# Depthwise convolution without GpSimd: four tiles on VectorE, four on TensorE, both begun on the first half of the GLU rows

## The chip, the cores and the metric
The program runs on all eight cores of one Trainium2 chip. The metric is the device time in microseconds of the slowest core. Each core computes 64 of the 512 prompt tokens (with the tokens ahead of them that the causal convolutions reach back to) and one of the eight sample sequences: M = 106 token rows per core in the stretch that the change touches.

## What is computed
One inference step of a two-layer trunk: an RWKV-7 layer, then a Conformer-convolution layer, each followed by a gated ConvFFN. The change is in the Conformer module of the second layer. Cut to it:

```python
def _conformer_conv(x, buf, w_in, b_in, dw_w, dw_b, ln_w, ln_b, w_out, b_out):
    C = x.shape[-1]                                        # 1024
    h = x @ w_in + b_in
    h = h[..., :C] * jax.nn.sigmoid(h[..., C:])            # GLU
    h, new_buf = _causal_dwconv(h, buf, dw_w, dw_b)        # depthwise, width 31
    h = jax.nn.silu(_layernorm(h, ln_w, ln_b, LN_EPS))
    return h @ w_out + b_out, new_buf
```

All data is fp32. Afterwards come a sandwich norm and the second ConvFFN.

## The kernel before
Every engine has its own hand-written instruction list, and semaphores tie them together; nothing is reordered by a tool. The kernel goes through four stages: the RWKV projections, its chunked scan, the first ConvFFN, the Conformer module with the second ConvFFN. Weights are streamed from HBM by SyncE in pieces of 1 MB through nine slots; a piece is issued when the piece nine before it has been used (L504).

The Conformer module works as follows. TensorE makes four up-projections n = 0 to 3 of 512 columns each (`up(NB + n)`), into PSUM banks 3, 0, 1, 2: n = 0 and 2 are the value columns of the first and the second half of the channels, n = 1 and 3 their gate columns. Some weight halves are split in two parts by ScalarE (L1410, `round_weights`) and VectorE (L1827, L1831, `low_weights`) first. VectorE turns each bank into scaled and biased rows (L1928, `glu_rows`), token-major. ScalarE takes the sigmoid of a half's gate columns (L1503), VectorE multiplies (L1935, `glu_ready`), TensorE transposes four 128-channel tiles of the half (L1100, `glu_turned`), and ScalarE copies them to `gcm` (L1507, `gcm_ready`), where each of the eight channel tiles has 30 history columns and 106 new ones. In the kernel before, all four up-projections stand in TensorE's list ahead of both groups of transposes, and both sigmoids and both copies follow one another.

The depthwise convolution is then 31 taps for each of eight tiles, three ways at once:
- TensorE, tiles 0 to 3: a tap is a matmul with a diagonal matrix of its weights (L1109). ScalarE makes the 124 diagonals (L1487, `diagonal`) in a ring of 56; the first 48 are made before the sigmoids and the rest behind the copies. ScalarE then evacuates each tile with its bias (L1512).
- VectorE, tiles 4 to 6: a tap is a multiply-add into `cvo` (first taps L1945, the others L1948), the three tiles in turn, each tap waiting for the former one of its own tile.
- GpSimd, tile 7: a multiply (L2055) and an add (L2061) for each tap.

When all have ended, TensorE makes the mean over channels (L1121, eight matmuls with a constant matrix), VectorE subtracts it, ScalarE squares, TensorE makes the variance (L1125), and so on to the output projection (L1011, pieces c0 to c3). `keep_warm` (L1003) are matmuls without a use.

An fp32 matmul stands in the profile as two MATMUL records.

Of the kernel before, what the change touches and what calls it, by code (L numbers as in the profile page):

```python
# [19 lines left out]
P = 128  # L20
# [51 lines left out]
DIAG_TILES = 4  # L72
DIAGS = DIAG_TILES * CW
DIAGS_BETWEEN = 8
POOL_TILE = KT - 1
# [116 lines left out]
def build(nc, a, out):  # L192
    with ExitStack() as ctx:
# [209 lines left out]
        def even_wide(name):  # L403
# [7 lines left out]
                 "r_copied", "chunk_full", "hi_first", "hi_second", "hi_used", "lo_first", "lo_second", "boot_ready", "h_ready", "wam_ready", "rinv_ready", "t_read", "heads_ready", "ks_done", "xk_hi", "xk_read", "xk_lo", "wk_hi", "wk_lo", "u_used", "first_row_in", "z_last", "h_hi", "h_lo", "diag_ready", "diag_used", "diag_done", "conv_diag", "conv_pool", "pool_conv", "pool_tap", "v_done", "r_done", "g_done", "newest_ready",  # L411
# [181 lines left out]
        def _(pe):  # L593
# [511 lines left out]
            for k in range(DIAG_TILES):  # L1105
                pe.wait_ge(sm["gcm_ready"], k // 4 + 1)
                for w in range(CW):
                    pe.wait_ge(sm["diag_ready"], k * CW + w + 1)
                    ins = pe.matmul(ps[:, 512 * k:512 * k + M], diag(k * CW + w), gcm[:, k, w:w + M], start=w == 0, stop=w == CW - 1)  # L1109
                    if w < CW - 1:  # L1110
                        ins.then_inc(sm["diag_used"], 1)
                ins.then_inc(sm["diag_done"], 1)
# [6 lines left out]
            pe.wait_ge(sm["gcm_ready"], 2)  # L1119
# [16 lines left out]
        def _(act):  # L1136
# [341 lines left out]
            def diagonal(i):  # L1478
                k, w = i // CW, i % CW
# [7 lines left out]
                f(diag(i), ident, ACT.Copy, scale=pcol("dww", w * KT + k)).then_inc(sm["diag_ready"], 1)  # L1487
# [5 lines left out]
            for n in range(1, 4):  # L1493
                for i in range(2):
                    round_weights(NB + n, i)
                for i in range(DIAGS_BETWEEN * (n - 1), DIAGS_BETWEEN * n):
                    diagonal(i)
            for i in range(DIAGS_BETWEEN * 3, len(diag_at)):
                diagonal(i)

            for z in range(2):
                act.wait_ge(sm["glu_rows"], 2 * z + 2)
                f(gg[0:M, 512 * z:512 * z + 512], gg[0:M, 512 * z:512 * z + 512], ACT.Sigmoid).then_inc(sm["sig_ready"], 1)  # L1503
            for z in range(2):
# [5 lines left out]
            for k in range(DIAG_TILES):  # L1510
                act.wait_ge(sm["diag_done"], k + 1)
                f(cvo[:, k, :], ps[:, 512 * k:512 * k + M], ACT.Identity, bias=pcol("dwb", k)).then_inc(sm["conv_diag"], 1)  # L1512
# [18 lines left out]
        def _(dve):  # L1531
# [387 lines left out]
            for z in range(2):  # L1919
                for j, dst in enumerate((ga, gg)):  # L1920
                    n = 2 * z + j
                    if n + 1 < 4:
                        low_weights(NB + n + 1)
                    if n == 0:

                        dve.wait_ge(sm["ffn_out"], 16 * 2)
                    dve.wait_ge(sm["up_ready"], NB + n + 1)
                    v.scalar_tensor_tensor(dst[0:M, 512 * z:512 * z + 512], up_bank(NB + n), stat[0:M, 9:10],  # L1928
                                           rows[0:M, 5 + j, 512 * z:512 * z + 512], ALU.mult, ALU.add).then_inc(sm["glu_rows"], 1)
                    dve.wait_ge(sm["glu_rows"], n + 1)  # L1930
                    dve.sem_inc(sm["up_taken"], 1)
            for z in range(2):
                dve.wait_ge(sm["sig_ready"], z + 1)
                c = slice(512 * z, 512 * z + 512)
# [5 lines left out]
            last = {}  # L1940
            for w in range(CW):
                for k in range(DIAG_TILES, POOL_TILE):
                    src, tap = gcm[:, k, w:w + M], pcol("dww", w * KT + k)
                    if w == 0:
                        ins = v.tensor_scalar(cvo[:, k, :], src, tap, pcol("dwb", k), ALU.mult, ALU.add)  # L1945
                    else:
                        after(last[k])
                        ins = v.scalar_tensor_tensor(cvo[:, k, :], src, tap, cvo[:, k, :], ALU.mult, ALU.add)  # L1948
                    last[k] = seq(ins)
# [6 lines left out]
            dve.wait_ge(sm["conv_diag"], DIAG_TILES)  # L1956
            dve.wait_ge(sm["conv_pool"], 1)
# [13 lines left out]
        def _(pool):  # L1971
# [73 lines left out]
            for l in range(2):  # L2045
                if l:
                    pool.wait_ge(sm["hist_in"], 32)
                    pool.wait_ge(sm["gcm_ready"], 2)
                    dst = cvo[:, POOL_TILE, :]
                    for w in range(CW + 1):  # L2050
                        if w < CW:

                            if w >= 2:
                                pool.wait_ge(sm["pool_conv"], w - 1)
                            p.tensor_tensor(csq[:, w % 2, :], gcm[:, POOL_TILE, w:w + M], pcol("dww", w * KT + POOL_TILE).to_broadcast([P, M]), ALU.mult).then_inc(sm["pool_tap"], 1)  # L2055
                        if w:
                            pool.wait_ge(sm["pool_tap"], w)
                            if w > 1:
                                pool.wait_ge(sm["pool_conv"], w - 1)
                            onto = dst if w > 1 else pcol("dwb", POOL_TILE).to_broadcast([P, M])  # L2060
                            p.tensor_tensor(dst, onto, csq[:, (w - 1) % 2, :], ALU.add).then_inc(sm["pool_conv"], 1)  # L2061
                    pool.wait_ge(sm["pool_conv"], CW)
                    pool.sem_inc(sm["conv_pool"], 1)

# [126 lines left out]
```

## Time and profile before

| | |
|---|---|
| timed runs | 694.63 and 702.99 us, median 698.81 |
| profiled execution | 682.81 us |
| its span on the slowest core (core 4) | 680.2 us |
| the other cores' spans | 673.5 to 679.4 us |
| mean granted clock of TensorE | 0.952 to 0.967 of full |
| share of the span busy: TensorE matmul, VectorE, ScalarE, GpSimd | 95%, 57%, 49%, 7% |

The span runs from the first to the last instruction of a core. Times in the rows are microseconds from its start. A busy share is an average over stages with different limits, so the stretch of the convolution (about 470 to 545 us) has to be read by itself.

### The profile page before, as it was taken

How to read it: one execution, taken by the hardware profiler on the slowest of the kernel's cores; microseconds unless marked ns; L12 is line 12 of the kernel's file. 1: busy time of each engine (PE TensorE's matmuls, PEld its weight loads, DVE VectorE, ACT ScalarE, POOL GpSimd, SP SyncE). 2: the span in 40 equal slices, each digit the busy share in tenths (PEclk: the TensorE clock that was granted, in tenths of full speed). 3: DMA queues.
4: the chain of work that ended last, by engine and by line, in shares of the span. 5: the costliest groups of instructions: out<-in, count | busy, mean ns of one | idle time of the engine just before them, and what ended most of it. 6: DMA issues, size and time to landing. Idle time of an engine off the chain costs nothing.

```text
span 680.2 us, 14430 instructions; the slowest of 8 cores (673.5 to 680.2 us)
## 1 busy us (share of the span) xinstructions
PE 645.4 (95%) x6164; PEld 474.6 (70%) x6164; DVE 390.6 (57%) x691; ACT 335.9 (49%) x688; POOL 45.8 (7%) x92
## 2 busy tenths in 40 slices
PE   8999999999999999999999999997989898999994
PEld 7887878778889899989845665643569534666661
DVE  0997547654970124444734767764369525578753
ACT  3426565411002347552225766656877243776753
POOL 1000000000010020102200000000048000000000
PEclk9999998887999579999999999997989898999998
DMA  7801110523418313430097999999770063999921
GB/s 196 251 1 63 62 63 2 156 80 84 182 63 219 63 65 125 140 130 5 17 326 276 307 332 332 344 345 342 263 270 1 14 211 118 308 326 342 336 91 32
DMA packets 40155, 117.00 MB, mean 172 GB/s; under 512 B 24479, under 2 KB 24607, under 8 KB 27429
## 3 DMA queue, kind: packets, MB, share of 16 engines
q1 hardware_dynamic: 29728, 113.43, 50.5%
q10 hardware_dynamic: 10365, 2.66, 1.9%
q8 instruction: 48, 0.79, 0.5%
q14 instruction: 14, 0.11, 0.1%
HBM read 112.13 MB, written 4.05 MB: 171 GB/s over the span
## 4 chain that ended last, share of the span: by engine, by line
PE 72%; DVE 10%; DMA 8%; ACT 4%; SPq 3%; issue 2%; ACTq 0%; DVEq 0%
PE ps L605 18%; PE ps L1011 11%; PE ps L735 9%; PE ps L1033 6%; PE ps L648 5%; PE ps L1046 5%; PE ps L1048 5%; PE ps L1047 5%; DVE sb_arena L1948 5%; DMA sb_arena<-w 4%; SPq L504 3%; PE ps L871 2%; DMA sb_base<-w 2%; PE ps L753 1%; DMA sb_arena<-xT 1%
## 5 line engine op out<-in xcount | busy, mean ns | idle before, releaser
L605 PE MATMUL ps<-sb_arena,sb_base 128*128 128x261 f32 (+1 forms) x448 | 101.0, 399 | 2.2 <-DMA sb_base<-w 1.6
L605 PEld LDWEIGHTS ps<-sb_arena,sb_base 128*128 128x128 f32 (+1 forms) x448 | 81.0, 196 | 19.1 <-issue 5.3
L1046 PE MATMUL ps<-sb_w_hi,sb_hT_hi 128*106 128x512 f32 x164 | 71.5, 436 | 0.2 <-DVE sb_w_lo L1831 0.2
L1048 PE MATMUL ps<-sb_w_hi,sb_hT_lo 128*106 128x512 f32 x164 | 64.7, 395 | 0.0
L1047 PE MATMUL ps<-sb_w_lo,sb_hT_hi 128*106 128x512 f32 x164 | 64.5, 393 | 0.0
L1902 DVE SCALAR_TENSOR_TENSOR sb_arena<-sb_arena,sb_par 128x106 f32<-128x106 f32 x176 | 44.1, 323 | 21.1 <-ACT sb_arena L1441 20.8
L1011 PE MATMUL ps<-sb_arena 128*106 128x512 f32 x112 | 50.5, 594 | 2.4 <-DVE sb_arena L1910 2.4
L1410 ACT ACTIVATE sb_w_hi<-sb_arena 128x2048 fp32r<-128x2048 f32 x22 | 41.9, 1905 | 9.4 <-PE ps L1048 3.5
L1011 PE MATMUL ps<-sb_base,sb_arena 128*106 128x512 f32 x96 | 42.9, 595 | 1.5 <-DVE sb_arena L1910 1.0
L1410 ACT ACTIVATE sb_w_hi<-sb_base 128x2048 fp32r<-128x2048 f32 x19 | 36.0, 1906 | 13.2 <-PE ps L1048 9.5
L1827 DVE TENSOR_TENSOR sb_w_lo<-sb_arena,sb_w_hi 128x2048 fp32r<-128x2048 f32 x13 | 29.8, 2293 | 18.8 <-ACT sb_w_hi L1410 18.7
L1046 PEld LDWEIGHTS ps<-sb_w_hi,sb_hT_hi 128*106 128x106 f32 x164 | 27.8, 169 | 16.3 <-issue 6.0
L1487 ACT ACTIVATE sb_arena<-sb_con,sb_par 128x128 f32<-128x128 f32 x124 | 37.3, 387 | 0.6 <-issue 0.4
L1047 PEld LDWEIGHTS ps<-sb_w_lo,sb_hT_hi 128*106 128x106 f32 x164 | 27.9, 170 | 13.0 <-issue 4.0
L1831 DVE TENSOR_TENSOR sb_w_lo<-sb_base,sb_w_hi 128x2048 fp32r<-128x2048 f32 x13 | 29.8, 2290 | 12.3 <-ACT sb_w_hi L1410 12.2
L1011 PEld LDWEIGHTS ps<-sb_arena 128*106 128x106 f32 x112 | 18.1, 172 | 24.5 <-issue 21.6
L1048 PEld LDWEIGHTS ps<-sb_w_hi,sb_hT_lo 128*106 128x106 f32 x164 | 27.7, 169 | 10.1
L1033 PE MATMUL ps<-sb_arena 128*106 128x512 f32 x72 | 33.5, 617 | 0.7 <-issue 0.4
L735 PE MATMUL ps<-sb_early,sb_arena 64*64 64x64 f32 x992 | 32.6, 219 | 0.8 <-DVE sb_early L1707 0.8
L1011 PEld LDWEIGHTS ps<-sb_base,sb_arena 128*106 128x106 f32 x96 | 15.8, 172 | 24.2 <-issue 20.1
L735 PEld LDWEIGHTS ps<-sb_early,sb_arena 64*64 64x64 f32 x992 | 30.5, 135 | 2.1 <-DVE sb_early L1707 1.9
L1441 ACT ACTIVATE sb_arena<-ps,sb_par 128x106 f32<-128x106 f32 x88 | 31.6, 451 | 0.0
(224 smaller groups left out, 1117.5 us busy)
## 6 DMA issues: line engine op xcount, KB each, us to landing
sb_base<-w SPq DMA_DIRECT2D x51, 1024.0 KB, 11.3
sb_arena<-w SPq DMA_DIRECT2D x45, 1024.0 KB, 13.2
sb_arena<-rows SPq DMA_DIRECT2D x1, 2688.0 KB, 20.1
sb_arena<-xT SPq DMA_DIRECT2D x4, 522.0 KB, 8.8
inverse<-sb_arena SPq DMA_DIRECT2D x4, 384.0 KB, 7.6
products<-sb_early ACTq DMA_DIRECT2D x8, 128.0 KB, 2.7
sb_arena<-products ACTq DMA_DIRECT2D x2, 512.0 KB, 5.1
sb_early<-w SPq DMA_DIRECT2D x1, 1024.0 KB, 7.2
```

What stands on the lines that cost most here:

```text
L605: ins = pe.matmul(ps[m, o:o + HALF], lhs, rhs[:, HALF * z:HALF * z + HALF], start=start, stop=stop)
L648: ins = pe.matmul(ps[:, o:o + HALF + 1], lhs, rhs[:, c:c + HALF + 1], start=start, stop=stop)
L735: ins = pe.matmul(o[e:e + HS], lhs[e:e + HS], rhs[e:e + HS], start=start, stop=stop)
L1011: ins = pe.matmul(out_rows[:, 512 * z:512 * z + 512], lhs[:, k0 + i, :], w[:, i, 512 * z:512 * z + 512], start=k0 + i == 0, stop=k0 + i == ...
L1033: ins = pe.matmul(up_bank(u), hT[:, x, :], w[:, k, :], start=x == 0, stop=x == KT - 1)
L1046: pe.matmul(up_bank(u), hT_hi[:, x, :], hi[:, k, :], start=x == 0, stop=False)
L1047: pe.matmul(up_bank(u), hT_hi[:, x, :], lo[:, k, :], start=False, stop=False)
L1048: ins = pe.matmul(up_bank(u), hT_lo[:, x, :], hi[:, k, :], start=False, stop=x == KT - 1)
L1410: f(w_hi[i][:], slot(INDEX[name]), ACT.Copy).then_inc(sm["hi_second" if i else "hi_first"], 1)
L1487: f(diag(i), ident, ACT.Copy, scale=pcol("dww", w * KT + k)).then_inc(sm["diag_ready"], 1)
L1902: ins = v.scalar_tensor_tensor(c, raw[:, t, w:w + M], pcol("ffw", (l * FW + w) * 2 * FT + t), c, ALU.mult, ALU.add)
L1948: ins = v.scalar_tensor_tensor(cvo[:, k, :], src, tap, cvo[:, k, :], ALU.mult, ALU.add)
```

## The change
GpSimd's part is taken out, with its three semaphores. VectorE has tiles 0, 1, 2 and 7, TensorE tiles 3 to 6. The first half (tiles 0 to 3) is gated, transposed and copied by channel ahead of the last up-projection's end: TensorE's transposes of the first half stand before `up(NB + 3)`, and behind it TensorE does 13 taps of tile 3 and VectorE 15 taps of tiles 0 to 2 before the last GLU rows, then 3 and 6 more around the second gate. ScalarE's diagonals are placed between these steps (8, the two roundings, 20, sigmoid, 16, copy, 12, sigmoid, copy, 68). Once the second half is there, VectorE weaves tile 7's taps in between the other three tiles'. The three `keep_warm` matmuls ahead of the mean are gone.

```diff
+VEC_TILES = [0, 1, 2]
+VEC_LAST = KT - 1
+DIAG_TILES = [3, 4, 5, 6]
+DIAGS = len(DIAG_TILES) * CW
+TAPS_AHEAD = 13
+DIAG_STOPS = (8, 28, 44)
+TAPS_BETWEEN = 5
+TAPS_ALONE = 8
...
@@ tensor
-            for n in range(4):
-                up(NB + n)
+            def conv_taps(j, w0, w1):
+                for w in range(w0, w1):
+                    pe.wait_ge(sm["diag_ready"], j * CW + w + 1)
+                    ins = pe.matmul(ps[:, 512 * j:512 * j + M], diag(j * CW + w), gcm[:, DIAG_TILES[j], w:w + M], start=w == 0, stop=w == CW - 1)
+                    if w < CW - 1:
+                        ins.then_inc(sm["diag_used"], 1)
+                return ins
             for z in range(2):
+                for n in ((0, 1, 2), (3,))[z]:
+                    up(NB + n)
+                if z:
+                    pe.wait_ge(sm["up_taken"], NB + 2)
+                    pe.wait_ge(sm["hist_in"], 32)
+                    pe.wait_ge(sm["gcm_ready"], 1)
+                    conv_taps(0, 0, TAPS_AHEAD)
                 pe.wait_ge(sm["glu_ready"], z + 1)
...
-            pe.wait_ge(sm["gcm_ready"], 2)
-            keep_warm(3, turn_bank(1))
+            for j in range(len(DIAG_TILES)):
+                if j == 1:
+                    pe.wait_ge(sm["gcm_ready"], 2)
+                conv_taps(j, 0 if j else TAPS_AHEAD, CW).then_inc(sm["diag_done"], 1)
             pe.wait_ge(sm["conv_part"], 1)
-            pe.wait_ge(sm["conv_diag"], DIAG_TILES)
-            pe.wait_ge(sm["conv_pool"], 1)
+            pe.wait_ge(sm["conv_diag"], len(DIAG_TILES))
@@ scalar
+            for i in range(DIAG_STOPS[0]):
+                diagonal(i)
+            for i in range(2):
+                round_weights(NB + 2, i)
+            for i in range(DIAG_STOPS[0], DIAG_STOPS[1]):
+                diagonal(i)
+            gate_columns(0)
+            for i in range(DIAG_STOPS[1], DIAG_STOPS[2]):
+                diagonal(i)
+            by_channel(0)
+            for i in range(DIAG_STOPS[2], len(diag_at)):
+                diagonal(i)
+            gate_columns(1)
+            by_channel(1)
             for i in range(len(diag_at), DIAGS):
                 diagonal(i)
@@ vector
+            glu_rows(0)
+            low_weights(NB + 2)
+            glu_rows(1)
+            glu_gate(0)
+            glu_rows(2)
             dve.wait_ge(sm["hist_in"], 32)
+            dve.wait_ge(sm["gcm_ready"], 1)
+            conv_taps(0, TAPS_BETWEEN)
+            glu_rows(3)
+            conv_taps(TAPS_BETWEEN, TAPS_BETWEEN + 1)
+            glu_gate(1)
+            conv_taps(TAPS_BETWEEN + 1, TAPS_ALONE)
             dve.wait_ge(sm["gcm_ready"], 2)
+            n = 0
+            for w in range(TAPS_ALONE, CW):
+                for k in VEC_TILES:
+                    if k == VEC_TILES[0] or (k == VEC_TILES[-1] and n < CW - (CW - 1 - w)):
+                        conv_tap(VEC_LAST, n)
+                        n += 1
+                    conv_tap(k, w)
+            for w in range(n, CW):
+                conv_tap(VEC_LAST, w)
@@ gpsimd
-                    dst = cvo[:, POOL_TILE, :]
-                    for w in range(CW + 1):
-                        if w < CW:
...
-                            p.tensor_tensor(csq[:, w % 2, :], gcm[:, POOL_TILE, w:w + M], pcol("dww", w * KT + POOL_TILE).to_broadcast([P, M]), ALU.mult).then_inc(sm["pool_tap"], 1)
...
-                            p.tensor_tensor(dst, onto, csq[:, (w - 1) % 2, :], ALU.add).then_inc(sm["pool_conv"], 1)
...
-                    pool.sem_inc(sm["conv_pool"], 1)
```

`conv_tap(k, w)` is the former tap of VectorE: a multiply-add into `cvo[:, k]`, with a wait for the last tap of the same tile.

## Rows read from the trace of the kernel before
**Rows 1.** Chain that ended last: start us, us, engine, line, count.
```profile
491.30 6.88 PE ps L1033 x16
498.20 0.76 DVE sb_arena L1928
499.10 1.43 DVE sb_arena L1935 x2
500.56 0.60 PE ps L1100 x4
501.18 0.53 ACT sb_arena L1507
502.93 31.36 DVE sb_arena L1948 x90
534.40 2.05 PE ps L1121 x16
544.41 14.00 PE ps L1011 x32
```
**Rows 2.** Timeline of TensorE: start us, us, line, operation [idle before].
```profile
499.90 1.25 PE L1100 MATMUL ps<-sb_con,sb_arena 106*128 106x106 f32 x8 [1.74 <-DVE sb_arena L1935]
501.30 29.54 PE L1109 MATMUL ps<-sb_arena 128*128 128x106 f32 x248 [0.15 <-issue]
530.68 2.76 PE L1003 MATMUL ps<-sb_con 128*128 128x512 f32 x6
```
**Rows 3.** Timeline of GpSimd, three of its rows.
```profile
505.49 0.36 POOL L2055 TENSOR_TENSOR sb_arena<-sb_arena,sb_par 128x106 f32<-128x106 f32 x1
505.81 0.40 POOL L2061 TENSOR_TENSOR sb_arena<-sb_arena 128x106 f32<-128x106 f32 x1
...
506.29 0.36 POOL L2055 TENSOR_TENSOR sb_arena<-sb_arena,sb_par 128x106 f32<-128x106 f32 x1
...
526.17 1.03 POOL L2061 TENSOR_TENSOR sb_arena<-sb_arena 128x106 f32<-128x106 f32 x2
```
**Rows 4.** VectorE's taps in 503:527, then 527.3:534.3; ns min/median/max, first and last start.
```profile
L1948 DVE SCALAR_TENSOR_TENSOR sb_arena<-sb_arena,sb_par x61: 317/473/521, 502.9 to 526.9; 128x106 f32<-128x106 f32 x61
...
L1948 DVE SCALAR_TENSOR_TENSOR sb_arena<-sb_arena,sb_par x30: 312/316/432, 526.9 to 534.0; 128x106 f32<-128x106 f32 x30
```
**Rows 5.** Timeline of VectorE, taps of the FFN's convolution.
```profile
446.28 2.01 DVE L1902 SCALAR_TENSOR_TENSOR sb_arena<-sb_arena,sb_par 128x106 f32<-128x106 f32 x8
```
**Rows 6.** TensorE by half microseconds: stretch, us, busy, granted clock, DMA share, GB/s.
```profile
498.50:499.00 0.50, 0.00 (x0) 1.00 1.00 377
...
502.50:503.00 0.50, 0.50 (x5) 0.50 1.06 393
...
505.50:506.00 0.50, 0.50 (x7) 0.92 0.55 229
```
**Rows 7.** TensorE's tap records in 503:505.4 and in 506:530.9, columns as in rows 4.
```profile
L1109 PE MATMUL ps<-sb_arena x13: 414/421/421, 502.7 to 505.3; 128*128 128x106 f32 x13
...
L1109 PE MATMUL ps<-sb_arena x223: 275/275/275, 505.8 to 530.6; 128*128 128x106 f32 x112
```
**Rows 8.** Timeline of ScalarE.
```profile
478.96 1.91 ACT L1410 ACTIVATE sb_w_hi<-sb_arena 128x2048 fp32r<-128x2048 f32 x1 [1.72 <-PE ps L1048]
480.77 14.13 ACT L1487 ACTIVATE sb_arena<-sb_con,sb_par 128x128 f32<-128x128 f32 x48
494.92 1.28 ACT L1503 ACT_TABLE_LOAD   x1
...
498.98 0.63 ACT L1503 ACTIVATE sb_arena<-sb_arena 106x512 f32<-106x512 f32 x1 [2.14 <-DVE sb_arena L1928]
...
530.88 0.35 ACT L1512 ACTIVATE sb_arena<-ps,sb_par 128x106 f32<-128x106 f32 x1 [6.57 <-PE ps L1109]
```
**Rows 9.** Timeline of VectorE, the second GLU row block.
```profile
485.77 0.75 DVE L1928 SCALAR_TENSOR_TENSOR sb_arena<-ps,sb_stat,sb_arena 106x512 f32<-106x512 f32 x1 [1.38 <-PE ps L1033]
```
**Rows 10.** Stretches: us, busy of PE, PEld, DVE, ACT, POOL; clock, DMA share, GB/s.
```profile
506.00:509.00 3.00, 3.00 (x29) 3.00 (x28) 3.00 (x8) 3.00 (x11) 2.69 (x8) 1.00 0.07 27
...
548.00:551.00 3.00, 3.00 (x9) 1.20 (x8) 1.10 (x1) 1.87 (x2) 0.00 (x0) 1.00 0.68 191
...
600.00:610.00 10.00, 10.00 (x41) 6.22 (x40) 7.64 (x14) 6.52 (x10) 0.00 (x0) 1.00 0.98 328
```

More of the change, by code:

```diff
@@ L70 @@
 BL = CH // 2
[L72 to L75, printed above, removed]
+VEC_TILES = [0, 1, 2]
[6 more added lines that the diff above has]
+TAPS_ALONE = 8
 WARM = (16, 22)
@@ L1478, in diagonal @@
             def diagonal(i):
-                k, w = i // CW, i % CW
+                j, w = i // CW, i % CW
                 before = i - len(diag_at)
@@ L1492, in _, with gate_columns, by_channel @@
             act.dma_start(gcm[:, :, 0:NSTATE], a["ghist"]).then_inc(sm["hist_in"], 16)
[L1493 to L1501, printed above, removed]
+            def gate_columns(z):
                 act.wait_ge(sm["glu_rows"], 2 * z + 2)
                 f(gg[0:M, 512 * z:512 * z + 512], gg[0:M, 512 * z:512 * z + 512], ACT.Sigmoid).then_inc(sm["sig_ready"], 1)
-            for z in range(2):
+            def by_channel(z):
                 act.wait_ge(sm["glu_turned"], z + 1)
@@ L1507, in _ @@
                 f(gcm[:, 4 * z:4 * z + 4, NSTATE:NSTATE + M], ps[:, b:b + 512].rearrange("p (k n) -> p k n", n=P)[:, :, 0:M], ACT.Copy).then_inc(sm["gcm_ready"], 1)
+            for i in range(DIAG_STOPS[0]):
[12 more added lines that the diff above has]
+            by_channel(1)
             for i in range(len(diag_at), DIAGS):
                 diagonal(i)
-            for k in range(DIAG_TILES):
-                act.wait_ge(sm["diag_done"], k + 1)
-                f(cvo[:, k, :], ps[:, 512 * k:512 * k + M], ACT.Identity, bias=pcol("dwb", k)).then_inc(sm["conv_diag"], 1)
+            for j, k in enumerate(DIAG_TILES):
+                act.wait_ge(sm["diag_done"], j + 1)
+                f(cvo[:, k, :], ps[:, 512 * j:512 * j + M], ACT.Identity, bias=pcol("dwb", k)).then_inc(sm["conv_diag"], 1)
             small_store(out["p_glu"], ga[M - NSTATE:M], "glu_out")
@@ L1918, in _ @@
             dve.wait_ge(sm["rs_ready"], 2)
[L1919 to L1931, printed above, removed]
@@ L1932, in _, with glu_rows, glu_gate @@
-            for z in range(2):
+            def glu_rows(n):
+                z, j = n // 2, n % 2
+                c = slice(512 * z, 512 * z + 512)
+                dve.wait_ge(sm["up_ready"], NB + n + 1)
+                v.scalar_tensor_tensor((ga, gg)[j][0:M, c], up_bank(NB + n), stat[0:M, 9:10], rows[0:M, 5 + j, c], ALU.mult, ALU.add).then_inc(sm["glu_rows"], 1)
+                dve.wait_ge(sm["glu_rows"], n + 1)
+                dve.sem_inc(sm["up_taken"], 1)
+            def glu_gate(z):
+                c = slice(512 * z, 512 * z + 512)
@@ L1933, in _ @@
                 dve.wait_ge(sm["sig_ready"], z + 1)
-                c = slice(512 * z, 512 * z + 512)
                 v.scalar_tensor_tensor(ga[0:M, c], ga[0:M, c], cc("mask", 1)[0:M], gg[0:M, c], ALU.mult, ALU.mult).then_inc(sm["glu_ready"], 1)
-            dve.wait_ge(sm["hist_in"], 32)
-            dve.wait_ge(sm["gcm_ready"], 2)
[L1940 to L1949, printed above, removed]
+            last = {}
@@ new lines, in conv_tap, with conv_taps @@
+            def conv_tap(k, w):
+                src, tap = gcm[:, k, w:w + M], pcol("dww", w * KT + k)
+                if w == 0:
+                    ins = v.tensor_scalar(cvo[:, k, :], src, tap, pcol("dwb", k), ALU.mult, ALU.add)
+                else:
+                    after(last[k])
+                    ins = v.scalar_tensor_tensor(cvo[:, k, :], src, tap, cvo[:, k, :], ALU.mult, ALU.add)
+                last[k] = seq(ins)
+            def conv_taps(w0, w1):
+                for w in range(w0, w1):
+                    for k in VEC_TILES:
+                        conv_tap(k, w)
@@ L1950, in _ @@
+            n = 0
+            for w in range(TAPS_ALONE, CW):
+                for k in VEC_TILES:
+                    if k == VEC_TILES[0] or (k == VEC_TILES[-1] and n < CW - (CW - 1 - w)):
+                        conv_tap(VEC_LAST, n)
+                        n += 1
+                    conv_tap(k, w)
+            for w in range(n, CW):
+                conv_tap(VEC_LAST, w)
             after()
```

27 lines of the change are left out of this document (4 added, 23 removed).

## The prediction, made before the changed kernel was run
> **What bounds the kernel now.** I read the per-core view first (eight cores within 1% of each other, so the slowest one stands for all), then the chain of waits, since the change touches one stretch of some 50 us, then that stretch's instructions engine by engine. On the chain [rows 1] the reader is to see what passes the end on between 491 and 544: the fourth GLU up-projection on TensorE to 498.2, its rows on VectorE, the gate, the transposes, ScalarE's copy by channel (L1507), then VectorE's depthwise taps, 31.4 us for 90 of the 93, and only then the mean matmuls at 534.4. TensorE ends its 124 taps at 501.30 + 29.54 = 530.8 and then only fills time [rows 2]; GpSimd ends at 527.2 [rows 3]. So VectorE ends last, by about 3.5 us over TensorE. That is the wait that the change must shorten.
>
> The second thing to see is VectorE's pace. Its first 61 taps start from 502.9 to 526.9, 60 steps of 0.400 us; the 30 taps from 526.9 to 534.0 go in 29 steps of 0.245 us [rows 4]. The step changes exactly where GpSimd's last instruction ends (527.2). While both run, a GpSimd multiply starts at 505.49, its add at 505.81, the next multiply at 506.29: two in 0.80 us [rows 3], one for each 0.40 us tap. The two engines go in lockstep. A tap of the FFN, where GpSimd is idle, goes at 2.01/8 = 0.251 us [rows 5]. I take 0.245 for a tap alone, since it is the same line; 0.251 is the other end, and 0.400 is what it would be if GpSimd isn't the cause.
>
> The Trainium skill ("SBUF — State Buffer", Who interferes with whom) says that a VectorE instruction with two SBUF inputs contends with a GpSimd instruction that reads SBUF; the lockstep and its end at 527.2 agree.
>
> Third, TensorE's clock. After its idle time at 498.2 to 499.9 and the short bursts behind it, the granted clock is at the lower level (0.50, 1.2 GHz) from about 502.2 to 505.6 [rows 6]. A matmul record takes 2.6/12 = 0.217 us there and (530.6 - 505.8)/222 = 0.112 us at 2.4 GHz [rows 7]. A tap is two records: 0.433 or 0.223 us. The low stretch costs before some 1.7 us.
>
> **The change, part by part** (times of the profiled core; the old schedule gives every step that is not new).
>
> *GpSimd's tile goes.* 62 instructions vanish; VectorE has four tiles, 124 taps instead of 93. All on VectorE's path: 31 more at 0.245 = +7.6 us, while 60 steps fall from 0.400 to 0.245 = -9.3 us. By itself this part is worth only 1.7 us. Tile 7 is put between the others so that two of its taps are two steps apart at the closest, 0.49 us; a tap lasts 0.316 us, so its wait on its predecessor holds nothing.
>
> *First half of GLU rows ahead.* ScalarE's second rounding ends at 480.9; 20 diagonals at 14.13/48 = 0.294 us take it to 486.7 (8 of the 28 are before the rounding, as now), the table load of 1.28 and the sigmoid of 0.63 to 488.6 [rows 8]. The second GLU row block, which it waits for, is there at 486.5 [rows 9]. VectorE's gate (half of 1.43) gives 489.4. TensorE wants it when the third up-projection ends, at 491.3, so the wait costs nothing, with 1.9 us to spare. Four transposes (0.6 us) now stand ahead of the fourth up-projection, which ends at 498.8 instead of 498.2: +0.6 us on the path. It waits for no weights: before, it began at 491.1 without a wait, and now it begins later; the pieces behind it are all loaded by 509 and first wanted after 538 [rows 10].
> ScalarE makes 16 more diagonals (to 493.3) and copies the first four tiles by channel (493.9). VectorE, until now idle there for 6 us, does 15 taps, 3.7 us, to 497.6, 1.2 us before it must take the last GLU rows. ScalarE's other 12 diagonals end at 497.4, before its second sigmoid. Both queues are thus free when the path passes.
>
> *The last block's own path.* GLU rows 0.76 (499.6), sigmoid 0.63 (500.3), gate 0.7 (501.1). Three taps of VectorE fit in beside the sigmoid. TensorE meanwhile does 13 taps, 2.9 us, from 498.8 to about 501.8: the transposes wait behind them in its queue for some 0.7 us. Transposes to 502.4, ScalarE's copy to 503.1. Before, the copy was ready at 501.8. So the second half comes 1.3 us later (0.6 from the early transposes, 0.7 from the 13 taps), and six more of VectorE's taps run meanwhile: 24 in all are done at 503.1.
>
> *What is left at 503.1.* VectorE: 124 - 24 = 100 taps at 0.245 = 24.5 us, mean matmuls at 527.8 with the 0.1 us hand-over seen before. By 0.251: 528.4. TensorE: 124 - 13 = 111 taps from 502.4 at 0.223 = 24.8 us to 527.2, plus ScalarE's last evacuation of 0.35 us [rows 8]: 527.7. The two are level. ScalarE's 68 last diagonals take 20 us to 523.1 and its ring of 56 is full at the start, so it is ahead of TensorE throughout. I take TensorE at 2.4 GHz because the idle 1.7 us at 498.2 is filled: up-projection, 13 taps, transposes and taps follow without a gap.
>
> *The filler matmuls before the mean* (6 records at 530.7, [rows 2]) go. They lay beside VectorE's last taps. TensorE's gap there becomes 527.2 to 528.0, no longer than the 0.96 us it had. If the clock fell earlier for it, the mean's 2.05 us would double at most: +2 us; if the low stretch after the mean went, I would gain at most 1.
>
> **The sum.** Mean matmuls at 528.0 instead of 534.4: 6.4 us less. Everything behind hangs on them: the first output-projection weights are released by the projection at 544.4, and the queues stood empty before; from there TensorE and the DMA are both full to 650 [rows 10], so the shift is passed on whole. Profiled execution 682.8, span 680.2: it would be 676.4 and 673.8. The two timed runs (694.6 and 703.0, median 698.8) lie 1.7 to 3% above the profiled one; the same 0.94% off the median gives **692.3 us**.
>
> **The rivals.**
> 1. *Each tap waits for the end of the one before* once tile 7's close chain stands among them: the step is then a tap's own 0.316 us. 100 taps take 31.6 us, the mean comes at 534.8, 0.4 us later than before: 683.2 of the profiled. Against it: steps of 0.245 and 0.251 in both streams in which each tap waits for one three or four back [rows 4, 5]. 4%. The Trainium skill ("VectorE: DVE Perf Modes", The DRAIN you can't avoid) states this as the rule, that the next operation does not start until the pipe is empty; the steps alone are shorter than the 0.316 us of one tap, so here the trace does not show it. Its figure for an elementwise instruction of N elements (same page, The TRN2 errata), (N + 151)/0.96 ns, would be an estimate of 268 ns, and by that the sum would be some 2 us smaller.
> 2. *TensorE's clock falls in the taps anyway*, 3.4 us at 0.433 instead of 0.223: 1.7 us. TensorE is then last: mean at 529.4, 5.0 us less, 677.8. For it: the clock fell in just this place before [rows 6]. 14%.
> 3. *The early start does not happen*, because the first sigmoid behind 28 diagonals is late. It has 1.9 us to spare; beyond that TensorE waits with the last up-projection behind. If the 24 taps came after all, 24 x 0.245 = 5.9 us are lost: 0.5 us less than before, 682.3. 5%.
> 4. *Slower: GpSimd is not what slows the taps.* If the 0.400 us step stays for another reason (TensorE's and ScalarE's reading beside it, say), the 15 early taps take 6 us, the last GLU rows start at 499.9, three more taps delay the gate by 0.6, the copy is ready at 504.2 and 100 taps take 40 us: mean at 544.3, 9.9 us more, 692.7 of the profiled, 708.9 of the median. It becomes slower than before once a tap takes (534.3 - 503.1)/100 = 0.312 us. Against it: TensorE went on for 3.6 us after GpSimd stopped, and the taps were fast at once. 5%.
>
> The forecast (mean at 527.5 to 528.6) gets 72%.
>
> **How the numbers follow.** 86% of the chance lies between 4.9 and 6.9 us less. The rest is 0.5 less to 9.9 more. The spread of the shown executions (682.8 to 703.0) is larger than this: less 6.4 us it is 676.4 to 696.6. I give 678 to 700, which takes in rivals 1 to 3 and most of the shown spread, and leaves out the slow rival. About 2% is what a measurement can tell from no change; 2% is 14 us, more than twice the sum, so faster by over 2% has 6% (run spread alone), slower by over 2% 4% (rival 4 with some spread), within 2% 90%.
>
> **What would show it.** Step 1: taps of VectorE 0.24 to 0.25 us apart throughout. Step 2: 15 taps between 494 and 498, and transposes in two groups of four. Step 3: a clock of 1.00 from 499 to the mean. Step 4: VectorE and TensorE ending within 1 us of each other, near 527.5; the mean 6.4 us earlier against the end of the third up-projection; the stretch from the mean to the end unchanged, about 146 us. A tap step over 0.31 us, or a first half that is turned only after the last block, would make me wrong.

## The result, and the profile of the changed kernel

| | before | changed |
|---|---|---|
| ratio of the times, changed to before | | 0.9895, 95% interval 0.9872 to 0.9919 |
| lowest time of all runs | 681.38 us (26 runs) | 675.71 us (27 runs) |
| median time of all runs | 688.27 us | 691.68 us |
| profiled execution, its slowest core | 682.81 us, 680.2 us | 683.18 us, 680.3 us |
| stretch, third GLU row block to mean, by core | 43.02 to 43.23 us | 35.76 to 35.77 us |
| mean matmuls to the end, median core | 145.2 us | 145.7 us |

The medians take in executions in which one die of the chip had a lower clock than the other (17 of the 27 of the changed kernel); the ratio doesn't, and it is the result: 1.05% faster, some 7.2 us. The two profiled spans look alike for another reason. The cores come to the convolution at different times; in the profile of the changed kernel core 7 comes 9 us later than core 4 and so ends 9 us later, with the same stretch of 35.76 us. Most of that spread arises ahead of the change: core 7's output projection of the first layer already begins at 341.46, core 4's at 335.23 (before, the cores came to the third row block between 485.97 and 491.33). So the measure that I use from here on is the **stretch**: from the start of VectorE's third GLU row block (just behind the third up-projection) to the start of the mean matmuls. In the changed kernel it repeats to 0.01 us on all eight cores, in the kernel before to 0.2 us; where the granted clock was 0.81 in a part of it, it is longer (experiments below). Stretch and rest together are 188.3 us before and 181.5 after, 6.8 us less: the stretch gains 7.3, and the part from the mean on loses 0.5.

The chain of core 4 of the changed kernel (the core of [rows 1]), start and length in us:

```profile
489.88 6.87 PE ps L1037 x16
496.75 2.88 PE ps L1101 x26
499.63 0.36 PE ps L1118 x4
500.00 24.80 PE ps L1101 x222
524.82 0.36 ACT sb_arena L1530
525.18 0.14 issue
525.32 2.02 PE ps L1131 x16
527.36 1.05 DVE sb_arena L1996
528.43 0.92 ACT sb_arena L1535
529.35 0.04 issue
529.39 2.61 PE ps L1135 x16
...
535.23 14.00 PE ps L1015 x32
```

Where VectorE's taps stood in [rows 1], TensorE now stands without a gap: last up-projection, 13 taps (two records each), second transposes, 111 taps; then come ScalarE's last evacuation and the mean. VectorE and ScalarE of the same core, start, length, [idle before]:

```profile
489.55 0.75 DVE L1941 SCALAR_TENSOR_TENSOR sb_arena<-ps,sb_stat,sb_arena 106x512 f32<-106x512 f32 x1 [1.89 <-PE ps L1052]
...
492.82 2.95 DVE L1958 SCALAR_TENSOR_TENSOR sb_arena<-sb_arena,sb_par 128x106 f32<-128x106 f32 x12
496.79 0.75 DVE L1941 SCALAR_TENSOR_TENSOR sb_arena<-ps,sb_stat,sb_arena 106x512 f32<-106x512 f32 x1 [1.02 <-PE ps L1037]
...
500.59 0.33 DVE L1955 TENSOR_SCALAR sb_arena<-sb_arena,sb_par 128x106 f32<-128x106 f32 x1
500.84 23.81 DVE L1958 SCALAR_TENSOR_TENSOR sb_arena<-sb_arena,sb_par 128x106 f32<-128x106 f32 x99
```
```profile
479.00 5.94 ACT L1497 ACTIVATE sb_arena<-sb_con,sb_par 128x128 f32<-128x128 f32 x20
...
486.25 0.63 ACT L1505 ACTIVATE sb_arena<-sb_arena 106x512 f32<-106x512 f32 x1
...
491.46 0.50 ACT L1510 ACTIVATE sb_arena<-ps 128x424 f32<-128x424 f32 x1
```

The 100 taps behind the second copy take 24.06 us; from start to start a tap takes 0.240 (0.400 in most of [rows 4]). VectorE ends its taps at 524.65 and TensorE at 524.78, level within 0.13 us. But ScalarE's evacuation still stands behind TensorE's taps, so TensorE's path is the one that ends last, about half a microsecond behind VectorE's. The clock, in stretches of the same core (us, busy of PE, PEld, DVE, ACT, POOL, then the granted clock, DMA share, GB/s):

```profile
500.00:500.50 0.50, 0.50 (x6) 0.50 (x6) 0.50 (x3) 0.47 (x2) 0.00 (x0) 1.00 0.84 344
503.00:503.50 0.50, 0.50 (x7) 0.50 (x6) 0.50 (x4) 0.50 (x3) 0.00 (x0) 1.00 0.88 344
...
531.00:532.00 1.00, 1.00 (x6) 1.00 (x6) 0.00 (x0) 0.00 (x0) 0.00 (x0) 0.50 0.00 0
```

The low stretch at the start of the taps [rows 6] is gone on all eight cores. The one behind the mean, which the kernel before also had, is there on all eight.

### The profile page after: what moved, and what is told of

The parts are those of the page before. It is cut to its first block, busy times and chain, and to the rows that moved or that the text cites. A ratio compares the mean times of both kernels' runs of the same rounds, so it can differ in the third digit from the quotient of the medians.

```text
span 680.3 us, 14353 instructions; the slowest of 8 cores (666.6 to 680.3 us)
## 1 busy us (share of the span) xinstructions
PE 642.5 (94%) x6158; PEld 472.1 (69%) x6158; DVE 388.2 (57%) x722; ACT 335.2 (49%) x688; POOL 22.9 (3%) x30
## 4 chain that ended last, share of the span: by engine, by line
PE 81%; DMA 7%; DVE 5%; ACT 3%; issue 2%; SPq 0%; ACTq 0%; DVEq 0%
PE ps L609 18%; PE ps L1015 11%; PE ps L739 9%; PE ps L1037 6%; PE ps L652 5%; PE ps L1050 5%; PE ps L1052 5%; PE ps L1051 5%; DMA sb_arena<-w 4%; PE ps L1101 4%; PE ps L875 2%; PE ps L640 2%; PE ps L922 2%; DMA sb_base<-w 2%; DMA sb_arena<-xT 1%
## 5 line engine op out<-in xcount | busy, mean ns | idle before, releaser
L609 PE MATMUL ps<-sb_arena,sb_base 128*128 128x261 f32 (+1 forms) x448 | 104.1, 407 | 2.4 <-DMA sb_base<-w 1.8
L609 PEld LDWEIGHTS ps<-sb_arena,sb_base 128*128 128x128 f32 (+1 forms) x448 | 83.0, 200 | 20.8 <-issue 6.0
L1037 PE MATMUL ps<-sb_arena 128*106 128x512 f32 x72 | 33.7, 620 | 0.7 <-issue 0.4
```

The source lines that it names most:

```text
L609: ins = pe.matmul(ps[m, o:o + HALF], lhs, rhs[:, HALF * z:HALF * z + HALF], start=start, stop=stop)
L1037: ins = pe.matmul(up_bank(u), hT[:, x, :], w[:, k, :], start=x == 0, stop=x == KT - 1)
```

## The experiments

All give the stretch in us; before 43.07, changed 35.77. Most of these kernels were timed only one to three times, so their total times are not compared; the stretch is read from one profile of eight cores each. The edits are shown against the changed kernel, cut at the three dots.

### The two parts alone

`a_split_only`: the new split of the tiles, with the old order.

```
+            for n in range(4):
+                up(NB + n)
             for z in range(2):
-                for n in ((0, 1, 2), (3,))[z]:
-                    up(NB + n)
...
-                    conv_taps(0, 0, TAPS_AHEAD)
                 pe.wait_ge(sm["glu_ready"], z + 1)
...
-                conv_taps(j, 0 if j else TAPS_AHEAD, CW).then_inc(sm["diag_done"], 1)
+                conv_taps(j, 0, CW).then_inc(sm["diag_done"], 1)
...
+            for w in range(CW):
+                for k in VEC_TILES + [VEC_LAST]:
                     conv_tap(k, w)
```

> The stretch is measured from the start of the third GLU row block to the start of the mean matmuls: 43.07 us before, 35.77 after the change. This run has the new split (VectorE four tiles, TensorE four, GpSimd none, no filler matmuls) with the old order (both halves turned after the last block). If GpSimd's reading was what slowed the taps, they go at 0.24 us: first tap at 10.5, 124 taps take 29.8, stretch 40.6 us, so this part alone is worth 2.5 us. If the taps are slow for another reason (0.40 us each): 60 us. TensorE should show the low clock again at the start of its taps and end near 39.5.

Measured: 40.43 to 40.45 on seven cores. On core 0 it is 41.47; there the low clock at the start of TensorE's taps lasted 6.8 us and on the others 3.4. VectorE's 120 later taps, core 4:

```profile
497.81 28.86 DVE L1948 SCALAR_TENSOR_TENSOR sb_arena<-sb_arena,sb_par 128x106 f32<-128x106 f32 x120
```

A third more taps, and the mean comes 2.6 us earlier than with three tiles. The step of 0.24 us holds with TensorE and ScalarE at work beside it, so the slow rival of the prediction falls.

`b_early_only`: the new order, tile 7 on GpSimd as before, VectorE with tiles 0 to 2.

> The new order with GpSimd still doing tile 7; VectorE has tiles 0 to 2 only. 24 taps of VectorE are done at the second copy (11.0 us into the stretch), 69 are left. If GpSimd's reading slows them in lockstep, some 63 of them go at 0.40 us and 6 at 0.24: 26.7 us, mean at 38.0 (5.1 us less than before). If not, they take 17 us and GpSimd itself ends last, after 62 instructions in about 25 us, mean near 36.6. The parts would then be 2.5 and 5.1 against 7.3 together.

Measured: 37.91 to 37.99.

```profile
494.74 28.35 DVE L1959 SCALAR_TENSOR_TENSOR sb_arena<-sb_arena,sb_par 128x106 f32<-128x106 f32 x75
...
523.20 3.66 PE L1132 MATMUL ps<-sb_arena,sb_con 128*128 128x106 f32 x16 [2.75 <-DVEq L1986]
```

75 taps of three tiles take nearly what 120 of four took in the run before. TensorE waits 2.75 us for VectorE. The early start alone is worth 5.1 us, the split alone 2.6, both 7.3: they add up to within 0.4, and once the early start is there, taking GpSimd out gives 2.2 more.

### What of GpSimd slows a tap

Three kernels add 62 instructions to GpSimd, from the second copy on, that have nothing to do with the convolution:

```
+                    pool.wait_ge(sm["gcm_ready"], 2)
+                    for i in range(62):
+                        if i >= 2:
+                            pool.wait_ge(sm["spare_done"], i - 1)
+                        p.tensor_tensor(spare[:, i % 2], ident[:, 0:M], con[:, CAT["mean"]:CAT["mean"] + M], ALU.mult).then_inc(sm["spare_done"], 1)
```

`d_writes_only` has `p.memset(spare[:, i % 2], 0.0)` in the last line's place, `e_one_input` has `p.tensor_copy(spare[:, i % 2], ident[:, 0:M])`.

> The changed kernel with 62 added multiplies on GpSimd (128x106, both inputs from SBUF constants, the result into a spare tile that nobody reads), from the second copy on. They depend on no tap and no tap on them. If GpSimd's SBUF reads are the cause: 0.40 us for each tap beside them, some 62 taps slowed by 0.16, stretch 45 us. If it was GpSimd's dependence on the same tiles or its semaphores on shared data: stretch unchanged at 35.8.

> As the run with 62 multiplies, but 62 memsets of the same tile, which read nothing. If only reads collide with VectorE's second input: stretch 35.8, taps at 0.24. If any GpSimd instruction that touches SBUF collides, or semaphore traffic does: like the two-input run, 45.

> As the runs with 62 added multiplies (44.93 us) and 62 memsets (35.77), but 62 copies, which read one SBUF input. If any read of GpSimd collides with a tap's second input: each copy costs VectorE a step like the multiply's, 41 to 45 us, by how long a copy holds. If only a second input of GpSimd's does: 35.8.

Measured: 44.93, 35.77 and 36.11. GpSimd's and VectorE's rows of core 4 with two inputs, with none, with one; the rows by stretch have the columns named above, so VectorE's and GpSimd's counts are the third and the fifth:

```profile
500.84 24.50 POOL L2090 TENSOR_TENSOR sb_spare<-sb_con 128x106 f32<-128x106 f32 x62 [163.43 <-ACT sb_arena L1511]
...
501.25 33.33 DVE L1959 SCALAR_TENSOR_TENSOR sb_arena<-sb_arena,sb_par 128x106 f32<-128x106 f32 x99
...
501.00:505.00 4.00, 4.00 (x38) 4.00 (x38) 4.00 (x11) 4.00 (x15) 4.00 (x11) 1.00 0.95 375
...
526.00:530.00 4.00, 0.00 (x0) 0.00 (x0) 4.00 (x18) 0.00 (x0) 0.00 (x0) 0.61 0.19 48
```
```profile
497.25 8.07 POOL L2090 MEMSET sb_spare<- 128x106 f32 x62 [164.73 <-ACT sb_arena L1511]
...
497.48 23.82 DVE L1959 SCALAR_TENSOR_TENSOR sb_arena<-sb_arena,sb_par 128x106 f32<-128x106 f32 x99
...
498.00:502.00 4.00, 4.00 (x38) 4.00 (x38) 4.00 (x18) 4.00 (x15) 4.00 (x33) 1.00 0.86 340
```
```profile
515.86 15.70 POOL L2090 COPY sb_spare<-sb_con 128x106 f32<-128x106 f32 x62 [182.89 <-ACT sb_arena L1511]
...
516.12 24.66 DVE L1959 SCALAR_TENSOR_TENSOR sb_arena<-sb_arena,sb_par 128x106 f32<-128x106 f32 x99
...
518.00:522.00 4.00, 4.00 (x39) 4.00 (x37) 4.00 (x17) 4.00 (x15) 4.00 (x17) 1.00 0.34 139
```

With two inputs the lockstep is back: 11 instructions of each engine in the same 4 us, and 18 taps in 4 us once GpSimd is done. The 62 multiplies cost VectorE 9.5 us, 0.15 each; they share no data with it, so neither the tiles nor a dependence is the cause. Memsets cost nothing: 33 of them and 18 taps lie in the same 4 us, each engine at its own pace.

Copies, one input, cost 0.85 us for all 62, where I had expected either nothing or some 5 to 9. Yet the lockstep is there too: 17 copies and 17 taps in 4 us, and their starts alternate one by one, a pair every 0.254 us against 0.396 with the multiplies. So both reading kinds take turns with the taps, and what differs is the price of a turn, 0.014 or 0.156 us. Whether the second input makes that difference is not shown, for the two kernels differ in the operation too (a multiply against a copy), and no run has a multiply with one input from SBUF. The mean moved by 0.34 us only, since VectorE had half a microsecond to spare.

The Trainium skill ("SBUF — State Buffer", Who interferes with whom) has it that a VectorE instruction with two SBUF inputs contends with a GpSimd instruction that reads SBUF and not with one that only writes: multiply and copy, both in lockstep, and memset, which is not, all agree.

### TensorE's clock ahead of the taps

`f_no_taps_ahead` and `f_again`: no taps ahead, the gap open. `g_gap_filled` and `g2_gap_two_fillers`: five or two matmuls without a use in it. The edit of `g_gap_filled`; the open runs have it without the last line, and `g2_gap_two_fillers` has a 2 for the 5:

```
-TAPS_AHEAD = 13
+TAPS_AHEAD = 0
...
-                    conv_taps(0, 0, TAPS_AHEAD)
+                    keep_warm(5, turn_bank(1))
```

> The changed kernel with TensorE's 13 taps ahead of the second transposes left out of that place (all 124 taps stand behind them). TensorE is idle from the end of the last up-projection (7.0 us into the stretch) to the second gate (9.6). If an idle time like that makes the clock fall, as before the change: the taps take 27.8 + 1.7 us, mean near 40. If the clock stays at 2.4 GHz, the price is only the lost overlap: 124 taps from 10.0, mean at 38.4. The second copy comes 0.3 us earlier than in the changed kernel in both cases.

> The same, with five matmuls without a use in the place of the 13 taps (about 2.2 us), so that TensorE has nearly no idle time there but no taps done. Clock theory: no low stretch, mean at 38.4, and the difference to the run with the gap is the clock's price. Rival (the clock has nothing to do with the gap): low stretch in both, or in neither, and the same stretch in both.

> The changed kernel without its 13 taps ahead, with two matmuls without a use in their place. Such a matmul turned out to be two records of 0.44 us, so two of them take 1.8 of the 2.6 us that TensorE would be idle (five took 4.45 and delayed the transposes). If the idle time is what makes the clock fall: no low stretch in the taps, stretch 38.4 to 38.5. If not: 40.2, as with the gap open.

> The same with the gap left open, again: in the first run five cores had 40.16 us with a low stretch of the clock at the start of the taps, two had 38.53, one 41.64. Clock theory: 40.2 where the low stretch shows, 38.5 where it does not, and nothing between.

Measured: open 40.16 on five cores, 38.53 on two, 41.64 on one; filled with five 40.08 on all; filled with two 38.46 on two cores, 38.8 to 40.0 on the others; open again 38.53 to 41.65. The taps of core 1 with the gap open, then filled with five, each with the granted clock in 2 us of them:

```profile
499.69 29.48 PE L1101 MATMUL ps<-sb_arena 128*128 128x106 f32 x248
...
501.00:503.00 2.00, 2.00 (x11) 2.00 (x11) 2.00 (x10) 1.90 (x6) 0.00 (x0) 0.50 1.02 348
```
```profile
497.45 4.45 PE L1007 MATMUL ps<-sb_con 128*128 128x512 f32 x10
501.74 0.53 PE L1118 MATMUL ps<-sb_con,sb_arena 106*128 106x106 f32 x4
502.11 27.86 PE L1101 MATMUL ps<-sb_arena 128*128 128x106 f32 x248
...
503.00:505.00 2.00, 2.00 (x20) 2.00 (x19) 2.00 (x9) 2.00 (x8) 0.00 (x0) 1.00 0.97 324
```

The same 248 records take 1.62 us less behind the filled gap. Five fillers missed their stretch because I counted 2.2 us for them where they take 4.45, so the transposes came 1.6 us later than with the gap open; that loss hides the gain in the stretch, and only the rows above tell the two apart. Over the two runs with the gap open, 9 of 16 cores have a stretch at 1.2 GHz within the taps; over the two with it filled none of 16. It lasts 3.4 us on six of the nine, and on the five of them in the first run the mean comes 1.6 us later than without it. On the other three it lasts 6.8 us and costs 3.1 us (the stretches of 41.61 to 41.65). The clock does not fall on each core; of the four cores of these two runs that were granted 0.81 nowhere, it fell on all four.

That `f_again` would show nothing between 38.5 and 40.2 was wrong: four cores lie at 39.5 to 40.0 without any fall. The chip of the second pair granted 0.81 over long stretches, on these four up to 5 to 9 us into the stretch. So the comparison is only clean at 38.46 (filled) and 38.53 (open, no fall), and at 40.16 (open, a fall of 3.4 us).

### Tile 7 woven in or behind

`h_tile7_last`: the loop over tiles 0 to 2 first, tile 7's 31 taps behind it.

> The changed kernel with tile 7's 31 taps behind all others, each waiting for the one just before it, instead of woven in. If a tap's result is there about 0.36 us after its start, the last 31 taps take 11.2 us instead of 7.5: VectorE ends 3.7 later, stretch 39.0. If the step never depends on the wait: 35.8.

Measured: 39.03 to 39.05.

```profile
536.47 10.95 DVE L1958 SCALAR_TENSOR_TENSOR sb_arena<-sb_arena,sb_par 128x106 f32<-128x106 f32 x30
```

Core 4: (10.95 - 0.33)/29 = 0.366 us for a tap that waits for the one just before it, 0.240 when one or more stand between. That is the bound that the first rival needed: the price exists, but only at distance one.

### The filler matmuls around the mean

`i_filler_back` puts `keep_warm(3, turn_bank(1))` back ahead of the mean.

> The changed kernel with the three matmuls without a use back between TensorE's taps and the mean. They took 2.76 us at this place. In the changed kernel TensorE ends its taps as late as VectorE, so they are on the path: mean 2.1 us later, stretch 37.9. If the mean's and the variance's matmuls gained by a higher clock, up to 1 us of it comes back behind the mean. If they were free, as beside the old kernel's VectorE taps: 35.8.

Measured: 37.67, so 1.90 later; but mean to end is 143.5 to 143.8 us on seven cores (147.0 on one) against 145.5 to 145.9. Core 1:

```profile
524.55 2.76 PE L1007 MATMUL ps<-sb_con 128*128 128x512 f32 x6
527.14 1.93 PE L1132 MATMUL ps<-sb_arena,sb_con 128*128 128x106 f32 x16
531.14 2.03 PE L1136 MATMUL ps<-sb_arena,sb_con 128*128 128x106 f32 x16 [2.07 <-ACT sb_arena L1536]
533.01 1.90 PE L1007 MATMUL ps<-sb_con 128*128 128x512 f32 x4
536.42 13.98 PE L1015 MATMUL ps<-sb_base,sb_arena 128*106 128x512 f32 x32 [1.51 <-ACT sb_arena L1541]
```

On these seven cores the clock does not fall behind the mean: the variance takes 2.03 where it took 2.2 to 3.6, and the output projection starts 9.28 after the mean instead of 9.5 to 11.0. So the fillers cost 1.9 us ahead of the mean and give 1.9 back behind it. The change's third edit is worth about nothing either way, and what it did points to a better place: behind the mean, where TensorE waits 2.07 us in any case.

```
             ins.then_inc(sm["mean_ready"], 1)
+            keep_warm(2, turn_bank(1))
             pe.wait_ge(sm["csq_ready"], 1)
```

> The changed kernel with two matmuls without a use between the mean's matmuls and the variance's, where TensorE waits 2.07 us. Ahead of the mean three of them cost 1.9 us and gave back 1.9 behind, where the low stretch of the clock was gone. Here they should cost nothing (1.8 us in 2.07): stretch 35.77, and mean to end 143.7 instead of 145.7 us. If only fillers ahead of the mean hold the clock: 145.7.

> The two fillers behind the mean once more: the first run's chip granted a clock of 0.81 over long stretches, also ahead of the mean, which hid the answer. On a chip without it: stretch 35.77, mean to end 143.7 us on most cores against 145.7 in the changed kernel.

Measured: ratio to before 0.9861 (0.9814 to 0.9907) and 0.989 (0.9851 to 0.9929). The stretch is 35.77 on the two cores of the first run without the 0.81 level from the third row block to the mean, and up to 38.34 elsewhere. Mean to output projection is 9.35 or 9.36 on all 16 cores (in three runs of the changed kernel 9.35 to 10.98), and none of the 16 falls to 1.2 GHz in the 14 us behind the mean. Mean to end, however, was 149 to 159 us instead of the expected 143.7: both runs fell on chips that grant 0.81 for long stretches of the second ConvFFN, and on the second of these chips the changed kernel without the fillers takes the same 152 to 159. There the clock fell behind the mean on only one of eight cores without them, so that there was next to nothing to gain. What the fillers are worth at the end is therefore not shown by the total.

### A version from the reasons

`j_third_split`: since TensorE and VectorE are level and VectorE is idle early, the first half is gated and transposed between the two halves of the third up-projection, VectorE does 32 taps before the last row block, and takes 11 taps of tile 3 from TensorE. The partial sums meet in one addition:

```
+            up(NB + 2, lambda: turn_glu(0))
+            up(NB + 3)
...
+                if i == 24:
+                    k = DIAG_TILES[0]
+                    dve.wait_ge(sm["diag_done"], 1)
+                    after(last[k])
+                    seq(v.tensor_tensor(cvo[:, k, :], ps[:, 0:M], cvo[:, k, :], ALU.add))
```

`m_both` adds the two fillers behind the mean.

> A version made from the reasons: the first half's transposes stand between the two halves of the third up-projection, ScalarE's first sigmoid comes as soon as its rows are there, and VectorE uses its idle time there for taps; in return it takes 11 of TensorE's 31 taps of tile 3 and adds TensorE's partial sum from PSUM. If TensorE's and VectorE's taps together set the end: TensorE has 11 x 0.223 = 2.5 us less, VectorE has some 20 more taps early (4.8 us), 11 taps and one addition more (2.9 us); both 2 us earlier, stretch 33.7 us, ratio to the kernel before 0.986 to 0.987. Rival: the earlier transposes or VectorE's taps ahead of the third and fourth row block delay the up-projections, and the stretch stays at 35 or more.

> The changed kernel again, on the same chip and beside the same runs as the version above: stretch 35.77 us, ratio 0.989 to 0.990.

> The version with 11 taps of tile 3 moved to VectorE and the earlier first transposes, and these two fillers behind the mean. Stretch 33.46, mean to end 143.7 instead of 144.0 to 147.6: 177.2 us for both together against 188.3 before and 181.5 in the changed kernel. Ratio to the kernel before 0.984. If the fillers do nothing: 0.988.

> The version with both steps once more, for the same reason: stretch 33.46, mean to end 143.7, ratio 0.984; if the fillers give nothing, 0.988, as without them.

> The changed kernel on the same chip as the two: stretch 35.77, mean to end 145.5, ratio 0.9895.

| chip | kernel | median us | ratio to before | stretch | mean to output projection |
|---|---|---|---|---|---|
| first | changed | 676.00 | 0.9895 (0.9868 to 0.9923) | 35.77 | 9.57 to 10.98 |
| first | third split | 674.93 | 0.9879 (0.985 to 0.9908) | 33.46 | 9.38 to 11.10 |
| second | both | 690.40 | 0.9869 (0.9829 to 0.9909) | 33.44 to 33.55 on four cores | 9.35 to 9.38 |
| third | changed | 705.65 | 0.9893 (0.984 to 0.9946) | 36.7 to 37.4 | 9.35 to 9.57 |
| third | both | 703.55 | 0.9858 (0.9809 to 0.9907) | 33.50 to 35.39 | 9.38 |

The second and third row blocks, the addition and the hand-over of the third split, and the fillers of the version with both (core 4 each):

```profile
479.23 0.75 DVE L1949 SCALAR_TENSOR_TENSOR sb_arena<-ps,sb_stat,sb_arena 106x512 f32<-106x512 f32 x1 [1.38 <-PE ps L1041]
...
485.20 0.74 DVE L1949 SCALAR_TENSOR_TENSOR sb_arena<-ps,sb_stat,sb_arena 106x512 f32<-106x512 f32 x1
...
504.62 0.27 DVE L2009 TENSOR_TENSOR sb_arena<-ps,sb_arena 128x106 f32<-128x106 f32 x1
...
518.66 2.03 PE L1138 MATMUL ps<-sb_arena,sb_con 128*128 128x106 f32 x16 [1.07 <-DVEq L2013]
```
```profile
534.39 2.03 PE L1138 MATMUL ps<-sb_arena,sb_con 128*128 128x106 f32 x16 [1.06 <-DVEq L2014]
536.26 1.90 PE L1009 MATMUL ps<-sb_con 128*128 128x512 f32 x4
538.50 2.03 PE L1143 MATMUL ps<-sb_arena,sb_con 128*128 128x106 f32 x16 [0.33 <-ACT sb_arena L1544]
```

The third split takes 2.3 us off the stretch (33.7 expected), but 0.4 us of that is no gain. The first half's transposes now stand ahead of the stretch's start: the third row block begins 5.97 us behind the second and in the changed kernel 5.57. From the second row block to the mean it is 39.43 us against 41.33, so 1.9 us less. TensorE now waits 1.07 us for VectorE; a tap given back would take 0.24 us from VectorE and add 0.22 to TensorE, so that by my estimate 11 taps were two or three too many. In the total both versions have the lowest point estimates beside the changed kernel on the same chip, 0.2 and 0.35% below it, but the intervals overlap: that they beat it is likely, not shown. Both are faster than the kernel before. The ratio of 0.984 expected of the version with both was not reached (0.9869 and 0.9858), nor the 143.7 us from mean to end (148 to 158), on the two chips with the 0.81 level; and the changed kernel's stretch on the third chip was 36.7 to 37.4, not the expected 35.77.

## Why the prediction was right or wrong

**Wrong: what a measurement can tell.** The prediction named 0.94% less as the likeliest and then gave 90% to a change within 2%, because it took 2% as the limit of what a measurement can tell from no change. The step that failed is that sentence of "How the numbers follow", and no row stands behind its 2%. The measured change is 1.05% with an interval of 0.81 to 1.28%, well clear of zero. The case for it was in the trace: the stretch itself is the same within 0.2 us on all eight cores of the profile of before, while the shown times differ by up to 3%. I had read the stretch on one core only.

**Wrong: the time that the range was hung on.** The same paragraph takes 692.3 us from the two timed runs (694.63 and 702.99) and gives 678 to 700, although its own sum gives 676.4 from the profiled 682.81. That low end was left out without a reason. Nine of the changed kernel's 27 times lie at 675.71 to 679.72, six of them under 678. The median of all 27, 691.68, is close to 692.3 by luck: the median of the kernel before came out at 688.27 and not at the 698.81 that the forecast started from, and by these two medians the changed kernel would be the slower one.

**Right: what bounds, and half right: what ends last.** VectorE ended last before, TensorE and VectorE end their taps level after, as the forecast's fourth sign said (within 0.13 us). But the sum put VectorE at the end, and it is TensorE's path with ScalarE's evacuation.

**Right: GpSimd as the cause**, and its price. 0.155 a step was predicted from [rows 4]; the added multiplies cost 0.15 each with no data shared. The split alone was priced at 1.7 us less on VectorE's path and gave 2.6: the tap goes at 0.240, not 0.245 (0.6 us over 124), and the rest is the first taps, which [rows 4] don't count.

**Right: early start and cover.** First gate ready 1.9 us ahead of need (the third up-projection ended at 489.5, the gate at 487.66); 15 taps done with 1.0 us to spare before the last row block (1.2 predicted).

**Mis-sized: the transposes and the end of the path.** The mean comes 7.3 us earlier and not 6.4: the stretch is 35.77 where the forecast gives 528.0 - 491.33 = 36.67. That lies outside the 5.8 to 6.9 us of the forecast's 72%, and outside the 4.9 to 6.9 that had 86%; the rest of the chance lay on the other side, at smaller gains. From the start of the third row block to VectorE's first tap behind the second copy 11.77 us were predicted and 11.04 measured. Four transposes take 0.36 us in a queue that is running, not 0.6; I had read 0.60 from [rows 1], where TensorE starts them after a wait for the second gate. It counts twice (before the last up-projection and at the end), and the starts behind it come out closer than I had rounded them. On TensorE's path this makes 0.6 us; its 111 taps took the 24.8 us that were predicted. The other 0.3 us is the margin by which the forecast set the mean, at 528.0, behind TensorE's own 527.7, for VectorE's taps and their hand-over, which did not end last.

**Right: the clock at the taps.** The second rival, a fall all the same, was priced at 1.7; the gap runs show 1.6 us for a fall of 3.4 us (and 3.1 for one of twice the length). With the gap filled by taps it fell on none of the eight cores.

**Half right: the fillers.** That their removal would cost at most 2 us held, for 1.9 came later behind the mean. But it came through the variance and what follows it, not through the mean, whose 2.0 us stayed. That the removal would gain at most 1 did not hold: they would have stood on the path for 1.9. I wrote that they lay beside VectorE's last taps, and never worked out that they would stand on the path once TensorE is last. And "mean to end unchanged" held on the core that I had read (145.76 and 145.73) and to 0.5 us on the median core: 145.2 before, 145.7 after, with the clock low just behind the mean on all eight cores in both, and a second time some 30 us behind the mean on four cores before and on seven after.

**The rivals.** Each tap waiting for the end of the one before: no, except at distance one (0.366). The section of the Trainium skill cited for it ("VectorE: DVE Perf Modes", The DRAIN you can't avoid) itself says that a next operation that is not held starts earlier. The taps do so, 0.240 us apart while each lasts about 0.32. The 268 ns estimated from that page's (N + 151)/0.96, which it states for an fp32 `tensor_tensor` add, is longer than the 240 ns measured for a tap. The early start not happening: no. GpSimd not being the cause: refuted by three runs, the split without it, the early start with it, and the added multiplies.

## What to carry to other kernels

Before giving work to GpSimd beside VectorE, price what it takes from VectorE: here one of its two-input instructions cost VectorE 0.15 us, two of them made a tap, and VectorE does that tap itself in 0.24. Measure a local change on a stretch between two events on every core, since it can repeat to 0.01 us where the total spreads over 1%; and take a first event that the change does not move. Put matmuls that only hold the clock where TensorE waits in any case; on the path they cost time: here three of them, 2.76 us long, cost 1.9 ahead of the mean and gave back no more.

## What of the hardware was not expected

- GpSimd copies with one SBUF input go in lockstep with VectorE's two-input instructions as multiplies with two do, but a turn costs VectorE 0.014 us and not 0.156. Memsets neither fall into step nor cost anything.
- The clock's fall behind a gap of 2.5 us is not certain: 9 of 16 cores. Behind the mean, TensorE waits 2.07 us. With two fillers there the clock fell on none of 32 cores (four runs), without them on 23 of 32 (the changed kernel three times and the third split). On one and the same chip it fell on none of 16 with them and on 13 of 16 in the two gap runs without; on the third chip on none of 16 and on one of 8.
- Two of the chips granted 0.81 on every core over long stretches in which TensorE was fully busy. The kernel before took 698.85 and 711.95 us there, 682.56 on another. In three profiles of two further chips only some pairs of cores were granted 0.81, and in six profiles of yet another no core was.
